# Cached attention: the multiply of key pages by the query moved from GpSimd to VectorE

## The edit

VectorE waits for the page's transfer itself, multiplies the page by `qb` in place, waits for that result and sums it as before. GpSimd no longer multiplies; it only issues the transfers. Its request for page j (from 4 on) therefore waits only until VectorE has summed page j-4. The value pages now wait for the last sum instead of the last multiply.

```diff
                 if j >= 4:
                     pool.wait_ge(S("vp_used"), j // 2 - 1)
-                elif j >= 2:
+                elif j < 2:
+
                     pool.wait_ge(S("kp_used"), PAGES)
-                else:
-
-                    pool.wait_ge(S("kp_weighted"), PAGES)
                     pool.wait_ge(S("q_ps"), 4)
...
             pool.wait_ge(S("w_used"), 11)
-            for j in range(4):
+            for j in range(PAGES):
                 fetch_keys(j)
-            pool.wait_ge(S("qb_sb"), 1)
-            for j in range(PAGES):
-
-                pool.wait_ge(S(f"key_in{j % 4}"), 16 * (j // 4 + 1))
-                pool.tensor_tensor(key_buffer(j), key_buffer(j), qb, ALU.mult).then_inc(S("kp_weighted"), 1)
-                if 2 <= j < PAGES - 2:
-                    fetch_keys(j + 2)
             for j in range(4):
                 fetch_values(j)
...
             def key_page(j):
 
-                dve.wait_ge(S("kp_weighted"), j + 1)
+                if j == 0:
+                    dve.wait_ge(S("qb_sb"), 1)
+                dve.wait_ge(S(f"key_in{j % 4}"), 16 * (j // 4 + 1))
+                ch.link(tt(key_buffer(j), key_buffer(j), qb, ALU.mult))
                 dve.tensor_reduce(s_raw[:, j, :], key_buffer(j).rearrange("p (h d) -> p h d", h=H), AX.X, ALU.add
                                   ).then_inc(S("kp_used"), 1)
```

## What the kernel has to compute

```python
PAST_LEN, PAGE_SIZE, FOX_HEADS, FOX_HEAD_DIM = 2048, 128, 8, 128    # 16 pages of 128 keys
k_past = cache_fox_k[l, page_table].reshape(Bs, past, FOX_HEADS, FOX_HEAD_DIM)
...
def fox_sample(q, k_new, v_new, logf_new, k_past, v_past, logf_past):
    ...
    s_past = jnp.einsum('bthd,bshd->bhts', q, k_past, preferred_element_type=jnp.float32) * scale
    s_past = s_past + cq[..., None] + tail.transpose(0, 2, 1)[:, :, None, :]
    ...
    p = jax.nn.softmax(jnp.concatenate([s_past, s_new], axis=-1), axis=-1).astype(v_new.dtype)
```

## The kernel as it stood

| | |
|---|---|
| median of three runs | 846.64 us |
| profiled execution, its own time | 842.45 us |
| its span on the slowest core (core 3) | 840.7 us |
| TensorE matmuls busy | 660.2 us (79%) |
| VectorE busy | 218.9 us (26%) |
| ScalarE busy | 154.6 us (18%) |
| GpSimd busy | 132.8 us (16%) |
| bytes moved by DMA | 249.88 MB, mean 297 GB/s |

### Its profile

How to read it: one execution, slowest core, us unless ns; L and a number is a source line. 1 busy time by engine, 2 the same in 40 slices (tenths; PEclk the granted TensorE clock), 3 DMA queues, 4 the chain that set the end, 5 groups by cost and what they waited for, 6 DMA issues and landing times.

```text
span 840.7 us, 8689 instructions; the slowest of 8 cores (826.4 to 840.7 us)
## 1 busy us (share of the span) xinstructions
PE 660.2 (79%) x3767; PEld 358.4 (43%) x3767; DVE 218.9 (26%) x300; ACT 154.6 (18%) x236; POOL 132.8 (16%) x87
## 2 busy tenths in 40 slices
PE   2599995999999994999999996566666666566662
PEld 0378783879879961756952221111111111111110
DVE  2833655755543427234211000000000000000002
ACT  2332441224342124032212000000000000000002
POOL 4403567740321305000000000000000000000000
PEclk9799998899999997888877889999999999999997
DMA  8989988697875577999989999999999999999980
GB/s 262 330 306 323 322 287 299 230 284 208 270 233 161 194 258 242 316 337 340 340 281 326 345 343 338 326 346 348 346 326 339 343 345 334 328 346 350 344 272 20
DMA packets 38208, 249.88 MB, mean 297 GB/s; under 512 B 4669, under 2 KB 4813, under 8 KB 10582
## 3 DMA queue, kind: packets, MB, share of 16 engines
q1 hardware_dynamic: 32346, 228.66, 81.5%
q0 software_dynamic: 5536, 20.41, 7.5%
q10 hardware_dynamic: 288, 0.25, 0.1%
HBM read 247.56 MB, written 1.74 MB: 297 GB/s over the span
## 4 chain that ended last, share of the span: by engine, by line
DMA 46%; PE 43%; DVE 6%; ACT 2%; POOL 1%; issue 1%; SPq 0%; ACTq 0%; DVEq 0%; POOLq 0%
DMA raw<-weights_dram 40%; PE bank L1110 8%; PE bank L1112 7%; PE bank L1111 7%; PE bank L1089 5%; PE bank L1095 5%; PE bank L1080 3%; DMA pages<-kc_dram,idx 2%; DVE xl L880 2%; DMA more_pages<-kc_dram,idx 1%; DMA x_raw<-x_fm_dram 1%; DMA mem_raw<-mem_fm_dram 1%; DVE ml L842 1%; DVE lo L767 1%; PE bank L1253 1%
## 5 line engine op out<-in xcount | busy, mean ns | idle before, releaser
L1089 PE MATMUL bank<-raw,xa 128*34 128x512 f32 x704 | 176.4, 637 | 69.5 <-DMA raw<-weights_dram 69.5
L1110 PE MATMUL bank<-xh,whi 128*128 128x258 f32 x448 | 131.8, 294 | 14.4 <-DVE lo L767 14.4
L1112 PE MATMUL bank<-xh,lo 128*128 128x258 f32 x448 | 128.5, 287 | 0.0
L1111 PE MATMUL bank<-xl,whi 128*128 128x258 f32 x448 | 128.4, 287 | 0.0
L1095 PE MATMUL bank<-raw,hid_t 128*34 128x512 f32 x352 | 85.3, 608 | 49.5 <-DMA raw<-weights_dram 49.5
L1089 PEld LDWEIGHTS bank<-raw,xa 128*34 128x34 f32 x704 | 37.8, 117 | 198.5 <-DMA raw<-weights_dram 119.9
L767 DVE TENSOR_TENSOR lo<-raw,whi 128x2048 fp32r<-128x2048 f32 x36 | 90.4, 2515 | 55.5 <-ACT whi L546 55.3
L1110 PEld LDWEIGHTS bank<-xh,whi 128*128 128x128 f32 x448 | 86.8, 194 | 25.3 <-DVE lo L767 17.5
L1111 PEld LDWEIGHTS bank<-xl,whi 128*128 128x128 f32 x448 | 87.1, 194 | 0.1
L1112 PEld LDWEIGHTS bank<-xh,lo 128*128 128x128 f32 x448 | 86.7, 194 | 0.0
L546 ACT ACTIVATE whi<-raw 128x2048 fp32r<-128x2048 f32 x36 | 68.6, 1909 | 66.0 <-DMA raw<-weights_dram 59.5
(11 more groups left out here) (263 smaller groups left out, 598.4 us busy)
## 6 DMA issues: line engine op xcount, KB each, us to landing
raw<-weights_dram SPq DMA_DIRECT2D x212, 1024.0 KB, 32.5
x_raw<-x_fm_dram SPq DMA_DIRECT2D x4, 516.0 KB, 14.3
mem_raw<-mem_fm_dram POOLq DMA_DIRECT2D x2, 1024.0 KB, 9.2
cc<-cc_dram SPq DMA_DIRECT2D x1, 1153.0 KB, 12.4
s<-s_dram SPq DMA_DIRECT2D x1, 512.0 KB, 13.4
o_sts_dram<-s POOLq DMA_DIRECT2D x1, 512.0 KB, 3.0
cmk<-cmk_dram SPq DMA_DIRECT2D x1, 512.0 KB, 9.8
cmv<-cmv_dram SPq DMA_DIRECT2D x1, 512.0 KB, 10.7
```

Source lines behind the costliest of these rows:

```text
L1089: last = mm(out[HALVES[t], :], xa[:, 2 * i + j, :], raw[:, 512 * b:512 * b + 512], start=i == 0 and j == 0, stop=i == 7 and j == 1)
L1110: mm(out, whi[:, hs, cols], th[:, b, 0:n], start=b == 0, stop=False)
L1111: mm(out, whi[:, hs, cols], tl[:, b, 0:n], start=False, stop=False)
L1112: last = mm(out, los[s][:, cols], th[:, b, 0:n], start=False, stop=b == C - 1)
```

## Expected

Between about 95 and 170 us the chain of waits was taken to run through the key pages: gather, GpSimd's multiply, VectorE's sum, then `lo`. About half of VectorE's 9.7 us counted: 846.6 - 5 = about 841 us, range 832 to 850 us.

## Timing with the edit

The kernel now needs 1.3% less time.

| | before | changed |
|---|---|---|
| median | 845.92 us (4 runs) | 832.93 us (4 runs) |
| profiled execution | 842.45 us | 833.0 us |
| its span on the slowest core | 840.7 us | 831.2 us |

The ratio is 0.9871, 95% interval 0.9834 to 0.9907: 1.3% faster, or 10.9 us of 845.92 us (7.9 to 14.0 us).

The account below looks back on a forecast made before the run.

Parts of the forecast that it names:

- That VectorE would come out about 9.7 us shorter: VectorE, key stage: 21.2 us of waiting and 8 us of stretched subtractions removed, 19.6 us of multiplies added.
- That half of it would be lost: Key stage: about half of 9.7 us counted, as nearly full VectorE delays some panels and DMA engines are at 0.98.
- That deeper requests matter: Key-page gathers: asked for up to four pages ahead instead of two, so VectorE hardly waits; no separate size given.
- That the gain carries to the end: After the key stage: the weight stream runs full (share 1.00 at 350 to 400 us) and merely starts sooner.
- The way to the other side: VectorE, key stage: TensorE starves at each panel, 19.6 us of added work show with little given back, some 853 us.
- Its first condition: VectorE's page multiplies, key stage: they take more than the 1.22 us each that was priced.
- Its second: VectorE, in order, key stage: a late page blocks it in front of a split that TensorE needs; no separate size.

Follow-up runs that it names:

- spare multiplies on GpSimd: The changed kernel plus 16 multiplies of a spare 128x1024 tile on GpSimd, each behind a page request that does not wait for them: 855.11 us, ratio 1.0123.

## Looking back

### Why the prediction was right in direction and too small in size

The forecast was 841 us from 846.6 us, in a range of 832 to 850 us. The median was 832.93 us, inside the range at its very edge. Where 5 us had been forecast, the two medians are 13.0 us apart, and the ratio of 0.9871 makes it 10.9 us (7.9 to 14.0 us).

**The main cause.** The key pages had been gathered too few at a time. GpSimd waited for a page to land, multiplied it in 2.4 us, and only then asked for the page two ahead; a gather takes about 10 us from issue to landing under the weight stream, VectorE waited 21.2 us for pages, and behind it TensorE waited 10.5 us for its next operand. What follows a gather of 11.26 us in the chain of waits of the kernel before (start us, length us, what), and then TensorE's wait (us in total, times, longest):

```profile
138.98 2.35 POOL pages L493
141.36 1.22 DVE s_raw L798
142.57 4.41 DVE lo L767
```

```profile
PEld bank L1110 <- DVE lo L767: 10.5, 2, 10.4
```

The change asks for page j as soon as page j-4 is summed. Two runs show that it is this, and not where the multiply is done, that brought most of the gain. The old kernel, GpSimd multiplying, with requests three ahead instead of two took 0.9894 of the time of before (0.9848 to 0.9940), where the change took 0.9871. The changed kernel with requests held to two ahead took 0.9974 (0.9932 to 1.0017): most of the gain was lost, with no multiply on GpSimd. In the key stage, from the first page's sum to the end of the last one's, TensorE stood idle for 9.1 us before and 0.4 us after (median of the cores), and the stage ended 8.9 us earlier. Earlier requests shorten the stage by about 8 us with the multiply on either engine (73.3 to 65.0 us on GpSimd, 71.3 to 63.2 us on VectorE); moving the multiply is worth about 2 us beside that.

**That VectorE would come out about 9.7 us shorter: near the median stage, but not by its terms.** The forecast took away 21.2 us of waiting and 8 us of stretched subtractions and added 19.6 us of multiplies. On the same core, from 95 to 300 us, the multiplies cost 19.4 us at 1.22 us each and the subtractions fell by 7.5 us (58.5 to 51.0 us), both as forecast; but 4.7 of the 21.2 us came back as waits for pages. That sums to 4.6 us, and the key stage of that core fell by 5.8 us (73.5 to 67.8 us). The median stage of the eight cores fell by 10.1 us (73.3 to 63.2 us): there the waits for pages fell from 18.4 to 1.3 us, and VectorE's operations other than subtractions, multiplies and sums from 9.7 to 6.1 us, for which the forecast had no term. That 9.7 stands so close to 10.1 is in part luck.

**That half of it would be lost: wrong, and this is the step that failed.** Two reasons had been given. One was that a nearly full VectorE would delay TensorE: 7.1 us of work for each panel and qr item were called about TensorE's own time for the two. In the key stage of the changed kernel, 63.2 us on the median core, VectorE was busy for 57.6 us and TensorE for 62.7 us: VectorE was nearly full, as forecast, but TensorE's own time was the longer one. With VectorE's multiply cut to one head of eight, 14.8 us less work, the stage ended only 2.8 us earlier, and the kernel's ratio was 0.9865 (0.9812 to 0.9917), the same as with all of it within the noise of some 5 us: the multiplies cost little. VectorE is busy 14.79 of 15 us between 130 and 145 us, and TensorE 15.00 of 15 us beside it. A full VectorE did not delay TensorE there, as what it owed, the split made two items ahead, was ready in time. The other reason was that the DMA engines stood at 0.98 in the worst stretch. Over the stage as a whole, 95 to 170 us, their share was 0.83, and 0.96 after; one stretch of 15 us had been read for the stage.

**That deeper requests matter: said, and given no weight.** The forecast named the requests as a help to VectorE's waits and put its sum on GpSimd's place. The wait that it took away was the effect of the requests; had the multiply been moved with requests two ahead, the same sum would have forecast a gain, and the run measured 0.9974. So the direction came out right by a part of the change that the sum did not price.

**That the gain carries to the end: borne out, within the noise.** The median core ended the stage 8.9 us earlier, and its span was 825.0 instead of 832.0 us, 7.0 us shorter; the 10.9 us by the ratio (7.9 to 14.0 us) agree with 8.9 us. In the two profiled executions the slowest core, core 3, was 9.5 us shorter. Of these, 5.1 us were won by the end of the stage (170.7 to 165.6 us) and 4.3 us behind it, where between 350 and 450 us its granted clock was 0.78 of full speed before and 0.95 after, while the cores other than 2 and 3 had 0.93 to 0.98 before as well. That those 4.3 us are the clock which the core got in that execution is argued, not isolated. In the other direction, spare multiplies on GpSimd ended the stage 23.5 us later than in the changed kernel, and the ratio was 1.0123 instead of 0.9871, about 21 us. The link holds to some microseconds and no closer: with the spare multiplies and, beside them, pages asked for two ahead after each had landed, the stage ended 6.5 us earlier than that, at nearly the same ratio (1.0129).

**The way to the other side.** It priced VectorE's added work as showing in full, some 853 us. Its first condition came to pass only when GpSimd was made to multiply beside it: 855.11 us, with page multiplies of 2.17 us instead of 1.22 us. With no elementwise work on GpSimd the 1.22 us held. Its second, a late page that blocks VectorE, did show in small: on the slowest core of the changed kernel the last gather took 17.04 us, and TensorE waited 4.5 us for the VectorE operation behind that page.

### What to carry to other kernels

Where one engine issues a transfer only after it has handled an earlier one, count the transfers in flight per round trip first, and try an earlier request before moving work: here asking for each page one step sooner gave most of the gain. Work that is moved to a nearly full engine can be nearly free if what it owes the bottleneck is made ahead; an experiment that cuts that work to a fraction tells it at once. And before putting operations that read two SBUF tensors on VectorE, look whether GpSimd still computes beside them: here the same multiplies took 1.22 us without it and 2.17 us with it. Last, a forecast of a stage from one core's rows can miss the others: one core's stage fell by 5.8 us and the median by 10.1 us.

### What the runs showed of the hardware that was not expected

A VectorE operation that reads two tensors in SBUF and an elementwise operation of GpSimd do not run side by side. In the kernel before, a subtraction that began 0.03 us into a GpSimd multiply of 2.35 us took 4.48 us, close to the sum of the two alone (2.28 + 2.35 us). The multiply of 128x1024 took 1.21 us alone and up to 4.12 us beside GpSimd's multiplies; the subtraction 2.28 us alone and up to 4.80 us; the sums, which read one tensor, 1.20 to 1.22 us in every run. The Trainium skill, "SBUF — State Buffer", section "Who interferes with whom", says that a VectorE instruction with two SBUF inputs contends with a GpSimd instruction that reads SBUF, and that `tensor_reduce` never does on trn2; the traces agree, with these numbers.

The issue of a gather is held up too, with GpSimd computing nothing. In the changed kernel, first GpSimd's timeline and then VectorE's, 60 to 176 us (start us, length us, what):

```profile
114.02 0.94 POOL L469 DMA_INDIRECT pages<-kc_dram,idx  x1 [0.71 <-DVE s_raw L792]
...
123.66 2.74 POOL L469 DMA_INDIRECT more_pages<-kc_dram,idx  x1 [2.58 <-DVE s_raw L792]
131.83 1.68 POOL L469 DMA_INDIRECT more_pages<-kc_dram,idx  x1 [5.43 <-DVE s_raw L792]
```

```profile
123.31 2.28 DVE L758 TENSOR_TENSOR lo<-raw,whi 128x2048 fp32r<-128x2048 f32 x1
...
131.48 1.22 DVE L791 TENSOR_TENSOR pages<-pages,qb 128x1024 f32<-128x1024 f32 x1
```

The issue took 0.94 us when no such operation of VectorE was under way at its start, 1.68 us when it began 0.35 us into a multiply of 1.22 us, and 2.74 us when it began 0.35 us into a subtraction of 2.28 us. With the multiply cut to one head (0.28 us), the issues that had taken 1.68 us took 0.94 us, and those beside the subtraction still 2.74 us. The same section of the Trainium skill infers that `tensor_tensor` leaves descriptor generation alone; here it did not for an indirect gather, and the measurement decides. Whether it is the descriptors that wait or the gather's reading of its row numbers from SBUF, no run here parts.

A gather of 0.5 MB took 7.0 to 17.0 us to land on core 3 of the changed kernel, median 12.1 us. By the fit for transfers issued from GpSimd in the Trainium skill, "DMA: Bandwidth & Descriptors", section "Anatomy of one DMA — SWDGE (gpsimd) path", about 2.0 us plus the bytes at 436 GB/s, it would be an estimated 3.2 us: under a weight stream that keeps the DMA engines at a share of 0.96, the round trip has to be read from the trace.
